# Layer 1's diagonal score blocks: the bias matmul of 128 columns replaced by rows of the contraction and a matmul of six columns

## The diff under test

The slope leaves the rows and goes into the scale of the exponential, and the query copy is scaled by its inverse, a power of two. The four rows of the distance are so the same for all heads and are loaded once for each sequence. Rows 68 to 127 of the queries and keys, unused before, now hold 60 bends of the distance inside a block of 128. In a diagonal block, 64 columns are computed with `kn` and 64 with `kp`, over 128 rows, and a matmul of six columns (`fix`) mends the columns in the middle that 60 rows leave out. SyncE copies the rows from a small tile in SBUF, four copies for the queries and eight for the keys. `ext` shares its place with a buffer of layer 1's output, so VectorE's first write there waits for the copies. Left out below: the names of the semaphores and the places of the tiles.

```diff
@@ -128,6 +128,8 @@
     add("subln_g", 128, lambda: np.broadcast_to(inp["diff_subln_g"][0][None, :], (128, 128)))
     for nm in ("diff_lambda_q1", "diff_lambda_k1", "diff_lambda_q2", "diff_lambda_k2"):
         add(nm, 64, lambda nm=nm: np.broadcast_to(inp[nm][0][None, :], (128, 64)))
+    add("fix", 6, lambda: -2.0 * np.where(np.arange(128)[:, None] < 64, (np.arange(128)[:, None] >= 60) * np.maximum(np.arange(61, 67) - np.arange(128)[:, None], 0) * (np.arange(61, 67) < 64),
+                                          (np.arange(128)[:, None] < 68) * np.maximum(np.arange(128)[:, None] - np.arange(61, 67), 0) * (np.arange(61, 67) > 63)))
     add("ident", 128, lambda: np.eye(128, dtype=np.float32))
     pos = np.arange(S, dtype=np.float32)
     inv = (10000.0 ** (-np.arange(0, 32, 2, dtype=np.float32) / 32)).astype(np.float32)
@@ -140,33 +142,27 @@
         t[96:128] = np.sin(ang)[r % 16] * np.where(r < 16, -1.0, 1.0)[:, None]
         return t
     add("rope", S, rope)
-    q_ = np.arange(S)
-
-    def qext():
-        t = np.zeros((128, S), np.float32)
-        t[64] = 128.0 * (q_ // 128)
-        t[65] = q_ % 128
-        t[66] = 1.0
-        t[67] = 1.0
-        return t
-    add("qext", S, qext)
-
-    def kext():
-        t = np.zeros((128, S), np.float32)
-        for h in range(8):
-            slope = 2.0 ** (-(h + 1))
-            for sgn in range(2):
-                a = slope * (1.0 if sgn == 0 else -1.0)
-                b = h * 8 + sgn * 4
-                t[b] = -a
-                t[b + 1] = -a
-                t[b + 2] = a * 128.0 * (q_ // 128)
-                t[b + 3] = a * (q_ % 128)
-        return t
-    add("kext", S, kext)
-    slopes8 = 2.0 ** (-np.arange(1, 9, dtype=np.float64))
-    add("cdiag", 1024, lambda: (2.0 * slopes8[None, :, None] * np.minimum(np.arange(128)[None, None, :] - np.arange(128)[:, None, None], 0.0)
-                                ).reshape(128, 1024).astype(np.float32))
+
+    def ext():
+
+        b = np.arange(512) % 128
+        i = np.arange(60)[:, None]
+        t = np.zeros((128, 3, 512), np.float32)
+        t[68:, 0] = np.where(b[None, :] < 64, np.maximum(b[None, :] - i, 0), np.maximum(68 + i - b[None, :], 0))
+        t[68:, 1] = -2.0 * (b[None, :] == 68 + i)
+        t[68:, 2] = -2.0 * (b[None, :] == i)
+        return t.reshape(128, 1536)
+    add("ext", 1536, ext)
+
+    def line():
+
+        x = np.arange(S)
+        t = np.zeros((128, 3, S), np.float32)
+        t[64, 0], t[65, 0], t[66, 0], t[67, 0] = 128 * (x // 128), x % 128, 1.0, 1.0
+        t[64, 1], t[65, 1], t[66, 1], t[67, 1] = -1.0, -1.0, 128 * (x // 128), x % 128
+        t[64:68, 2] = -t[64:68, 1]
+        return t.reshape(128, 3 * S)
+    add("line", 3 * S, line)
 
     def band():
         out = np.zeros((128, 4, 5, 128), np.float32)
@@ -904,10 +903,11 @@
         a = area(0, [(S, BF16)] * 8 + [(16 * 129, BF16)] * 2 + [(6 * 512, BF16)])
         self.kp, self.kn = [a[0:2], a[2:4]], [a[4:6], a[6:8]]
         self.vh, self.pt1 = a[8:10], a[10]
-        a = area(48 * KB, [(S, BF16)] * 4 + [(8 * 128, BF16), (2 * 512, BF16), (3 * S, BF16), (512, F32), (512, F32), (258, F32)])
+        a = area(48 * KB, [(S, BF16)] * 4 + [(2 * 512, BF16), (3 * S, BF16), (512, F32), (512, F32), (258, F32)])
         self.qa = [a[0:2], a[2:4]]
-        self.cd, self.ost1, self.otr = a[4:7]
-        self.od, self.stg = a[7:9], a[9]
+        self.ost1, self.otr = a[4:6]
+        self.od, self.stg = a[6:8], a[8]
+        self.ext = area(64 * KB, [(3 * 512, BF16)])[0]
 
     def turns(self):
@@ -1300,28 +1300,34 @@
     bs = h % 2
     key = (s, "p1", t)
     b = bank(pe, k, "s", key, k.p_ready)
-    pe.wait_ge(k.kext_in[bs], (s, h))
+    pe.wait_ge(k.kext_in[bs], s)
+    pe.wait_ge(k.kline_in[bs], s)
+    pe.wait_ge(k.qline_in, s)
     pe.wait_ge(k.qext_in, s)
     pe.wait_ge(k.dve_out, (s, "kready", h, j // 4))
     pe.wait_ge(k.act_out, (s, "qk0", h, c))
     r = j - 4 * c
     q = k.qa[bs][m]
-    kp = k.kp[bs][m][0:68, j * 128:(j + 1) * 128]
-    kn = k.kn[bs][m][0:68, j * 128:(j + 1) * 128]
+    kp = k.kp[bs][m][:, j * 128:(j + 1) * 128]
+    kn = k.kn[bs][m][:, j * 128:(j + 1) * 128]
     q0 = c * 512
+
+    def part(keys, rows, lo, hi, start):
+        return pe.e.matmul(k.PS(b, lo, hi), keys[0:rows], q[0:rows, q0 + lo:q0 + hi], start=start, stop=True, skip_group_check=True)
+
     if r < 0:
-        ins = pe.e.matmul(k.PS(b), kp, q[0:68, q0:q0 + 512], start=True, stop=True, skip_group_check=True)
+        ins = part(kp, 68, 0, 512, True)
     elif r > 3:
-        ins = pe.e.matmul(k.PS(b), kn, q[0:68, q0:q0 + 512], start=True, stop=True, skip_group_check=True)
+        ins = part(kn, 68, 0, 512, True)
     else:
-        lo, hi = 128 * r, 128 * (r + 1)
-        pe.wait_ge(k.cd_in, s)
+        lo, mid, hi = 128 * r, 128 * r + 64, 128 * (r + 1)
         if r > 0:
-            pe.e.matmul(k.PS(b, 0, lo), kn, q[0:68, q0:q0 + lo], start=True, stop=True, skip_group_check=True)
-        pe.e.matmul(k.PS(b, lo, hi), kp, q[0:68, q0 + lo:q0 + hi], start=r == 0, stop=True, skip_group_check=True)
-        ins = pe.e.matmul(k.PS(b, lo, hi), k.ident, k.cd[:, h * 128:(h + 1) * 128], start=False, stop=True, skip_group_check=True)
+            part(kn, 68, 0, lo, True)
+        part(kn, 128, lo, mid, r == 0)
+        part(kp, 128, mid, hi, False)
+        ins = pe.e.matmul(k.PS(b, mid - 3, mid + 3), k.ident, k.fix, start=False, stop=True, skip_group_check=True)
         if r < 3:
-            ins = pe.e.matmul(k.PS(b, hi, 512), kp, q[0:68, q0 + hi:q0 + 512], start=False, stop=True, skip_group_check=True)
+            ins = part(kp, 68, hi, 512, False)
     ins.then_inc(k.scores_full.h, k.scores_full.mark(key))
     if t + 1 == len(k.t1) or k.t1[t + 1][0] != h:
         k.scores_full.also((s, "lasttile", h))
@@ -1540,8 +1546,8 @@
         act.wait_ge(k.scores_full, (s, "lasttile", h - 2))
     act.wait_ge(k.bank_full, key)
     b = k.banks.of[key]
-    act.e.activation(out=k.qa[bs][0][0:64, cols], in_=k.PS(b, 0, 512, 0, 64), func=AF.Copy, scale=0.125)
-    act.e.activation(out=k.qa[bs][1][0:64, cols], in_=k.PS(b, 0, 512, 64, 128), func=AF.Copy, scale=0.125).then_inc(
+    act.e.activation(out=k.qa[bs][0][0:64, cols], in_=k.PS(b, 0, 512, 0, 64), func=AF.Copy, scale=0.125 * 2 ** (h + 1))
+    act.e.activation(out=k.qa[bs][1][0:64, cols], in_=k.PS(b, 0, 512, 64, 128), func=AF.Copy, scale=0.125 * 2 ** (h + 1)).then_inc(
         k.act_out.h, k.act_out.mark(key))
@@ -1556,11 +1562,12 @@
 
 
 def act_s1(act, k, s, t):
+    h = k.t1[t][0]
     key = (s, "p1", t)
     if t >= 6:
         act.wait_ge(k.pv_done, (s, "p1", t - 6))
     act.wait_ge(k.scores_full, key)
-    act.e.activation(out=k.pt1[:, (t % 6) * 512:(t % 6 + 1) * 512], in_=k.PS(k.banks.of[key]), func=AF.Exp, scale=1.0).then_inc(
+    act.e.activation(out=k.pt1[:, (t % 6) * 512:(t % 6 + 1) * 512], in_=k.PS(k.banks.of[key]), func=AF.Exp, scale=2.0 ** -(h + 1)).then_inc(
         k.p_ready.h, k.p_ready.mark(key))
@@ -1619,7 +1626,8 @@
     dve.e.memset(k.epsb, EPS)
     dve.wait_ge(k.c_in, "cpers")
     dve.e.tensor_copy(out=k.ident, in_=k.cst("ident"))
-    dve.e.tensor_scalar(k.gsub, k.cst("subln_g"), 1.0 - lam_init, None, ALU.mult)
+    dve.e.tensor_copy(out=k.fix, in_=k.cst("fix"))
+    dve.e.tensor_scalar(k.gsub, k.gsub, 1.0 - lam_init, None, ALU.mult)
     for i, (a, b) in enumerate((("diff_lambda_q1", "diff_lambda_k1"), ("diff_lambda_q2", "diff_lambda_k2"))):
         dve.e.tensor_tensor(out=k.acc[:, i * 64:(i + 1) * 64], in0=k.cst(a), in1=k.cst(b), op=ALU.mult).then_inc(
             k.dve_mid.h, k.dve_mid.mark(("lt", i)))
@@ -1894,6 +1902,9 @@
         return
     ov = k.ost1[:, (c % 2) * 512:(c % 2 + 1) * 512].rearrange("p (a b) -> p a b", b=128)
     dve.wait_ge(k.dve_mid, (s, "r0", h, c))
+    if h == 0 and c == 0:
+        dve.wait_ge(k.kext_in[0], s)
+        dve.wait_ge(k.kext_in[1], s)
     if c >= 2:
         dve.wait_ge(k.bank_full, (s, "tr1", h, c - 2))
     elif h > 0:
@@ -2000,29 +2011,25 @@
     pool.e.dma_start(out=k.band, in_=k.cflat[:, off:off + n], max_dma_last_dim=8192).then_inc(k.band_in.h, k.band_in.mark((s, "band")))
 
 
-def pool_qext(pool, k, s):
-    qo = k.clay["qext"][0]
-    co, cn = k.clay["cdiag"]
+def pool_ext(pool, k, s):
+    off, n = k.clay["ext"]
     pool.wait_ge(k.bank_full, (s, 0, "gu", 0, 4, 0, 0))
-    for i in range(2):
+    pool.e.dma_start(out=k.ext[68:128, :], in_=k.cflat[68:128, off:off + n]).then_inc(k.ext_in.h, k.ext_in.mark(s))
+    off = k.clay["line"][0]
+    for bs in range(2):
         for m in range(2):
-            pool.e.dma_start(out=k.qa[i][m][64:68, :], in_=k.cflat[64:68, qo:qo + S]).then_inc(
-                k.qext_in.h, k.qext_in.mark(s if i and m else (s, i, m)))
-    pool.e.dma_start(out=k.cd, in_=k.cflat[:, co:co + cn]).then_inc(k.cd_in.h, k.cd_in.mark(s))
-
-
-def pool_kext(pool, k, s, h):
-    ko = k.clay["kext"][0]
-    bs = h % 2
-    if h >= 2:
-        pool.wait_ge(k.scores_full, (s, "lasttile", h - 2))
```

(52 more changed lines are left out.)

## The program it belongs to

```python
def alibi_slopes(n_heads):
    return jnp.asarray(2.0 ** (-8.0 * np.arange(1, n_heads + 1) / n_heads), dtype=jnp.float32)
...
        dist = jnp.abs(qpos[:, None] - kpos[None, :]).astype(jnp.float32)
        bias = -slopes[:, None, None] * dist[None]
        s = jnp.einsum('bqhmd,bkhmd->mbhqk', qblk, k).astype(jnp.float32) * scale + bias[None, None]
        p = jax.nn.softmax(s, axis=-1)
        a = (p[0] - lam * p[1]).astype(v.dtype)
        return jnp.einsum('bhqk,bkhe->bqhe', a, v)
```

## Baseline

| what | us |
|---|---|
| time, median of 3 (lowest to highest) | 3983.18 (3977.24 to 4026.56) |
| profiled execution: its time | 3993.29 |
| its span, slowest core | 3991.7 (97% TensorE busy) |
| 905 to 1560 us (layer 1's attention, first sequence): TensorE busy | 638.70 of 655.00 |
| the same stretch: ScalarE, VectorE busy | 536.15, 332.37 |
| the DMA of the distance rows of heads 0 and 1 is issued from | 875.5 |
| first diagonal block's matmul of layer 1 | 907.4 |
| per-head loads of the distance rows, from issue to landing (median) | 2.1 |

### Its profile

The page is one execution under the profiler, slowest core; times in us unless marked ns, Lnnn a source line. Parts: engine busy times, 40 slices in busy tenths (PEclk is TensorE's granted clock), DMA queues, the critical chain, the costliest instruction groups (busy, mean ns, idle before and its releaser), DMA issues.

```text
span 3991.7 us, 83620 instructions; the slowest of 8 cores (3967.6 to 3991.7 us)
## 1 busy us (share of the span) xinstructions
PE 3887.4 (97%) x29693; PEld 2178.5 (55%) x29693; DVE 1671.1 (42%) x3236; ACT 2160.1 (54%) x3984; POOL 237.5 (6%) x455
## 2 busy tenths in 40 slices
PE   6999999999999999999999999999999999999998
PEld 2555444447767674444446554444576776644445
DVE  4454423135543546325345443232455335552313
ACT  4999312127878885214259973121388887841211
POOL 0000000010000000000000001000100000001000
PEclk9999999999999999999999999999999999999999
DMA  4100445441110011546441014443310101036643
GB/s 115 32 15 18 73 66 86 71 65 18 19 18 10 11 23 33 118 86 150 72 97 50 15 26 84 67 86 67 55 19 11 18 11 21 12 62 101 126 75 73
DMA packets 67408, 217.06 MB, mean 54 GB/s; under 512 B 9184, under 2 KB 11744, under 8 KB 64320
## 3 DMA queue, kind: packets, MB, share of 16 engines
q0 software_dynamic: 57136, 171.31, 26.0%
q1 hardware_dynamic: 9584, 38.30, 2.8%
q10 hardware_dynamic: 288, 2.10, 0.2%
HBM read 364.86 MB, written 16.78 MB: 96 GB/s over the span
## 4 chain that ended last, share of the span: by engine, by line
PE 91%; DVE 4%; ACT 2%; issue 2%; DMA 1%; DVEq 0%; ACTq 0%; POOLq 0%
PE ps L1223 30%; PE ps L1238 13%; PE ps L1339 7%; PE ps L1186 6%; PE ps L1271 5%; PE ps L1315 3%; PE ps L1198 3%; PE ps L1313 3%; PE ps L1170 3%; PE ps L1370 3%; PE ps L1289 3%; PE ps L1352 2%; PE ps L1255 2%; PE ps L1119 1%; PE ps L1051 1%
## 5 line engine op out<-in xcount | busy, mean ns | idle before, releaser
L1223 PE MATMUL ps<-sb 128*128 128x512 bf16 x5632 | 1237.6, 381 | 10.1 <-DMA sb<-wflat 10.1
L1563 ACT ACTIVATE sb<-ps 128x512 bf16<-128x512 f32 x1760 | 946.5, 603 | 185.6 <-PE ps L1315 62.2
L1223 PEld LDWEIGHTS ps<-sb 128*128 128x128 bf16 x5632 | 553.0, 98 | 681.5 <-issue 42.6
L1531 ACT ACTIVATE sb<-ps 128x512 f32<-128x512 f32 x352 | 209.6, 597 | 870.5 <-PE ps L1223 867.5
L1339 PE MATMUL ps<-sb 128*128 128x129 bf16 x5280 | 587.7, 219 | 0.0
L1520 ACT ACTIVATE sb<-ps 128x512 bf16<-128x512 f32 x1024 | 536.3, 614 | 33.4 <-PE ps L1186 26.8
L1339 PEld LDWEIGHTS ps<-sb 128*128 128x128 bf16 x5280 | 435.6, 97 | 209.8 <-issue 0.2
L1762 DVE TENSOR_TENSOR sb<-sb,ps 128x512 f32<-128x512 f32 (+1 forms) x456 | 308.7, 677 | 558.1 <-PE ps L1238 301.3
L1804 DVE TENSOR_TENSOR sb<-sb,ps 128x512 bf16<-128x512 f32 x352 | 241.8, 687 | 709.8 <-PE ps L1223 673.0
L1238 PE MATMUL ps<-sb 128*128 128x512 bf16 x2464 | 533.0, 379 | 0.0
L1460 ACT ACTIVATE sb<-sb 128x512 bf16<-128x512 f32 (+3 forms) x296 | 176.7, 614 | 547.3 <-DVE sb L1762 543.1
(11 more groups left out here) (110 smaller groups left out, 3574.9 us busy)
## 6 DMA issues: line engine op xcount, KB each, us to landing
sb<-wflat POOLq DMA_DIRECT2D x214, 512.0 KB, 5.8
sb<-wflat POOLq DMA_DIRECT2D x133, 352.0 KB, 4.9
sb<-xT SPq DMA_DIRECT2D x18, 1024.0 KB, 8.7
outT<-sb SPq DMA_DIRECT2D x28, 512.0 KB, 6.6
sb<-wflat POOLq DMA_DIRECT2D x16, 256.0 KB, 5.4
sb<-wflat POOLq DMA_DIRECT2D x8, 384.0 KB, 5.6
sb<-xT ACTq DMA_DIRECT2D x2, 1024.0 KB, 12.8
outT<-sb SPq DMA_DIRECT2D x8, 256.0 KB, 2.5
```

Of the source, the lines that this page charges most:

```text
L1223: ins = pe.e.matmul(k.PS(b), w[:, which * 1024 + kc * 128: which * 1024 + (kc + 1) * 128], k.HNap(kc, c * 512, (c + 1) * 512), start=kc == ...
L1563: act.e.activation(out=k.pt1[:, (t % 6) * 512:(t % 6 + 1) * 512], in_=k.PS(k.banks.of[key]), func=AF.Exp, scale=1.0).then_inc(k.p_ready.h, ...
```

## Forecast, written ahead of the run

The prediction took TensorE's matmul start pace to bound layer 1's attention. From 3983 us it took off 9 us for the diagonal tiles and added 1 us for ScalarE, giving 3975 us, range 3959 to 3990 us.

## Measured

New time over old: 0.9973, so close to no change.

The kernel after takes 3967.44 us (median of 8 runs, from 3966.28), the kernel before 3980.20 us (median of 8, from 3976.60). The ratio is 0.9973, with a 95% interval of 0.9962 to 0.9984: about 11 us less, within 2% and clear of noise.

What follows compares the result with a forecast made beforehand.

Steps and rivals of the forecast that it cites:

- TensorE's pace is what counts: Layer 1 attention, first sequence: TensorE sets the time, busy 638.7 of 655 us against ScalarE's 536 us.
- the reading of starts and not of durations: Diagonal block: cost is the pace at which matmuls start; the old two take 0.11 us from start to follower.
- 60 more rows of the contraction lengthen nothing: Diagonal block: going from 68 to 128 rows lengthens no matmul, 0.22 us against 219 ns.
- the scale in the exponential is free: Layer 1 exponential: the scales cost nothing new.
- The saving of a tile: 512 diagonal tiles: 3 to 24 ns saved in each, 2 to 12 us in all, taken as 9 us.
- the old pair: Diagonal block before: two 128-column matmuls, 110 ns to the start of the one behind them.
- the three new matmuls: Diagonal block after: two matmuls of 64 columns and one of six take 86 to 107 ns.
- 26 to 47 ns: Six-column matmul: cost range taken from 8-column matmuls elsewhere, since each still brings a weight load.
- What ScalarE keeps: Mostly diagonal tiles: ScalarE, 82% busy on average and more there, may keep 1 us of the saving.
- the row copies: Copies into rows 68 to 127: eight at a few us each fit in some 31 us before the first score.
- strongest way to a slower end: Eight row copies at 5 us or more each delay both sequences' first scores some 10 us; 4001 us with 2 us saved.
- the per-head loads were never waited for: Per-head loads that the change removes: never waited for, so no gain from their going.

## Afterwards

### Why the prediction was right, and where two of its terms were off

**The main cause.** The kernel became about 11 us faster (ratio 0.9973; 3980.20 to 3967.44 us in the medians, 3976.60 to 3966.28 us in the lowest times) because TensorE, which sets the pace in layer 1's attention, spends less time on the diagonal block of 512 tiles. With the block's matmuls put back as before, and all else of the change kept, layer 1's attention took 632.2 and 631.7 us in the two sequences, against 632.4 and 632.2 before the change and 627.4 and 626.7 after it, and the whole kernel's ratio to before was 0.9996 (0.9984 to 1.0009).

**The time.** 3975 us was forecast, in a range of 3959 to 3990; the measured 3967.44 us lies in it. The forecast was a gain of 8 us from a base of 3983 us; by the ratio the gain is 11 us, and the base measured 3980.20 with more runs. The range was wide enough to hold no change at all, so the time alone proves little; the runs speak for the mechanism.

**That TensorE's pace is what counts** held. So did the reading of starts and not of durations: the matmul of the identity lasted 219 ns with 128 columns and 168 ns with six, but it costs 58 and 27 ns of pace. That 60 more rows of the contraction lengthen nothing held too: a block computed by one matmul of 128 columns over 128 rows starts its follower after 56 to 58 ns, over 68 rows after 55 to 60 ns. That the scale in the exponential is free held: the exponential took 603 ns before and 605 ns after (means, core 4).

**The saving of a tile was undersized.** The prediction took 3 to 24 ns a tile and 9 us in all. From the starts (medians, core 6):

```
                            ns to the next start
before: 128 columns, 68 rows          55 (60 as first of a tile)
before: identity, 128 columns         58
before: wide part behind it           58 / 112 / 165  (128 / 256 / 384 columns)
after:  64 columns, first             32 (28 as first of a tile)
after:  64 columns, second            28
after:  identity, 6 columns           27 (29 ahead of 384 columns)
after:  wide part behind it           55 / 108 / 162
```

The block falls from 113 to 118 ns to 83 to 87 ns, and the wide part behind it gains 3 to 4 ns more. The diagonal parts take 63.5 us in a sequence where they took 71.3: 31 ns for each of the 252 tiles between the first and last start measured, 15.5 us in both sequences. The 9 us of the prediction are 18 ns a tile. Of the missing 13 ns, some 4 lie in the old pair, which it had at 110 ns, some 6 in the three new matmuls, which its 9 us put at 92 ns, and the rest in the wide part, which it left out. The six-column matmul came out at the low end of the 26 to 47 ns that the prediction had from layer 0. With 64 columns in its place the attention of both sequences was only 1.3 us longer, so what it costs is a floor for each matmul, and columns below 64 hardly count. The Trainium skill, "TensorE: Matmul & The Clock Gate", section Back-to-back issue gap, has an issue floor of about 25 ns for 1 to 64 columns; by that table the block would come to some 75 ns, as an estimate. The trace has 27 ns for six columns and agrees on the floor. The same section gives about 81 ns as the sustained spacing of 128-column matmuls that each bring a load; here it is 55 to 58 ns, and the measurement decides.

**What ScalarE keeps was undersized too.** The prediction had 1 us. Of the 15.5 us that TensorE saves in the diagonal parts, 5.0 come back as longer gaps between other matmuls, 4.1 of them directly in front of a score tile, and 10.5 reach the end. With the exponential cut to 256 columns in the kernels before and after alike, only 2.1 us came back, 0.8 of them in front of a score tile, and the two were 13.3 us apart in the attention. So at least 2.9 us are ScalarE's, and 2.1 us stay open. Two errors of opposite sign, 6.5 us too little saved and 4 us too little given back (if the open 2.1 are counted in), left the sum near the mark; that they offset each other was luck. The rows of waits understate this: the scores' wait for the exponential rises only from 7.6 us to 8.5 us in the first sequence as listed. With the exponential cut it falls to 1.4 us in the kernel before, 6.2 us less, yet the attention falls by 10.8 us. Idle time is counted from the modelled end of a matmul, which lies well behind the time at which the next could start (165 ns behind for a 384-column one: 0.33 us of duration, 0.165 us to the next start), so shorter gaps are hidden. The Trainium skill says in "Perfetto Trace Analysis", section Tensor Engine Instruction, that such an end is an estimate; this trace shows that the rows overlap, and not how their ends come about.

**The copies and loads.** The prediction gave the row copies a few us each, and its strongest way to a slower end was 5 us or more each. They took 9.4 to 15.0 us from issue to landing on one core, longer than either. But they ran side by side: issued within 9 us, the last landed by 894.2 us, ahead of the first score at 903.8, so nothing waited. The step priced them as if latencies added up. That the per-head loads were never waited for held: without them, and with the old matmuls, the attention was 0.7 us shorter in both sequences together.

### What to carry to other kernels

Price a narrow matmul by the spacing of its starts: below about 64 columns it costs the same 27 to 28 ns, so a matmul of six columns is only worth it when it replaces a wide one, and splitting 128 columns into two of 64 costs next to nothing. Free rows of the contraction are the cheaper place for a correction: filling 60 of them cost the matmuls 3 ns at most. Where a second engine is as busy in the stretch as ScalarE was here (82%), expect a part of the saving back, here a third of it in all, and measure the stretch from first to last start, since the listed waits of TensorE hide gaps shorter than its pipeline.

### What the runs showed of the hardware that was not expected

- Leaving the six-column matmul out saved 24 ns a tile and not its 27: the wide matmul behind takes 4 to 5 ns more when what ran ahead of it was 64 columns wide (59, 112 and 167 ns against 55, 108 and 162), as if the narrow one let the next load run ahead. The cause of these few ns was not tested.
- Copies of 240 KB from SBUF to SBUF in 1 KB pieces, eight within 9 us, took 9.4 to 15.0 us each to land, where the 16 KB loads of before took 2.1 us; the time from issue to landing says little of what several in flight take together.
